# Pooling mixer of the first layer: weights applied to the raw residual, token averages as banded TensorE products, residual loaded in four parts

### What does this kernel compute?

```python
def rms_norm(x, g):
    xf = x.astype(jnp.float32)
    y = xf * lax.rsqrt(jnp.mean(xf * xf, axis=-1, keepdims=True) + EPS)
    return (y * g.astype(jnp.float32)).astype(x.dtype)

def pool_mixer(h, w_groups, scale):          # POOL_WINDOWS = (2, 4, 8, 16), 4 groups of 256 channels
    ...
    for gi, w in enumerate(POOL_WINDOWS):
        c = cs[:, :, gi]
        lag = jnp.pad(c, ((0, 0), (w, 0), (0, 0)))[:, :L]
        cnt = jnp.minimum(pos, float(w))[None, :, None]
        outs.append((c - lag) / cnt - hg[:, :, gi])
    p = jnp.stack(outs, axis=2).astype(h.dtype)
    y = jnp.einsum('blgc,gcd->blgd', p, w_groups).reshape(B, L, D_MODEL)
    return y * scale
```

### What does the change do?

The gain is multiplied into the residual (`gained`) while the squares are being taken. TensorE multiplies this with the pooling weights and leaves tokens on the partitions: four outputs of 128 tokens by 512 channels, and one for the last 32 tokens. ScalarE copies them out of PSUM, times the root of each token, which now is a column (`token_sums`). The averages less the token itself are then one product per chunk with banded matrices, which GpSimd and VectorE build at the start (`opening`, `within`), in three pieces of 143, 128 and 16 columns. VectorE takes the results out with the pooling scale, where ScalarE did before, and does so behind its low parts; ScalarE squares them. The second high part of the first gate and up tile moves behind three of ScalarE's copies. GpSimd sums six chunks of squares ahead of the mixer and four behind it, where TensorE took each chunk. The residual comes in four transfers; some tables come later in the load order. TensorE gets 14 filler products at the start and 8 ahead of the first gate and up products. The transfer of the third gate and up tile waits for the five token outputs in place of the last pooled product.

```diff
@@ -93,7 +93,7 @@
-SUMMED = {"ffnpre0": 6, "ffnpost0": 7, "pre1": 6, "mixpost1": 7, "ffnpre1": 6, "ffnpost1": 7,
+SUMMED = {"mixpre0": 6, "mixpost0": 4, "ffnpre0": 6, "ffnpost0": 7, "pre1": 6, "mixpost1": 7, "ffnpre1": 6, "ffnpost1": 7,
           "norm1": 6, "norm2": 7, "ple": 6, "final": 6}
@@ -142,6 +142,14 @@
 GATE_AT = [(0, ML_H + ML_D), (ML_H, ML_D), (ML_H + ML_D, ML_H + ML_D), (2 * ML_H + ML_D, ML_D)]
+BLOCK = 32
+LAST = T - BLOCK
+REACH = P + max(WINDOWS) - 1
+U_BANK = (0, 2, 4, 1, 3)
+POOL_BANK = (0, 2, 4, 5)
+HS_PARTS = 4
@@ -256,9 +264,11 @@
         take = carve()
-        hp = take(KD, PADT + T)
-        win = take(2 * len(WINDOWS), 2, PADT + T)
-        pooled = take(KD, T)
+        gained = take(KD, T)
+        by_tokens = take(2, D)
+        by_last = take(256)
+        within = take(len(WINDOWS), P)
+        opening = take(len(WINDOWS), REACH)
         brow = take(3 * P)
@@ -367,7 +377,9 @@
-            return mix[:, c, :] if name in ("pre1", "norm1", "ple") or name.startswith("ffnpre") else sq[:, (SQ0[name] + c) % 4, :]
+            if name == "mixpost0":
+                return gained[:, c, :]
+            return mix[:, c, :] if name in ("mixpre0", "pre1", "norm1", "ple") or name.startswith("ffnpre") else sq[:, (SQ0[name] + c) % 4, :]
@@ -458,9 +470,11 @@
         def _(sp_):
-            sp_.dma_start(hs[:, :, :], a["hT"]).then_inc(sem("hs_loaded"), 16)
-            sp_.dma_start(vec[:, :], a["vec"]).then_inc(sem("consts_loaded"), 16)
-            sp_.dma_start(cst[:, :], a["cst"]).then_inc(sem("consts_loaded"), 16)
+            for i in range(HS_PARTS):
+                part = slice(i * KD // HS_PARTS, (i + 1) * KD // HS_PARTS)
+                sp_.dma_start(hs[:, part, :], a["hT"][:, part, :]).then_inc(sem(f"hs_loaded{i}"), 16)
+                if i == 0:
+                    sp_.dma_start(vec[:, :], a["vec"]).then_inc(sem("vec_loaded"), 16)
@@ -494,28 +508,33 @@
-            def stream(name, before_third=None):
+            def stream(name, before_third=None, before_second=None):
                 size = dict((x, z) for x, _, z in STREAM)[name]
 ...
                 for i in range(min(SLOTS, n)):
+                    if i == 1 and before_second:
+                        before_second()
                     if i == 2 and before_third:
 ...
             stream("w_pool")
-            sp_.dma_start(row[:, :], a["row"]).then_inc(sem("tables_loaded"), 16)
-            sp_.dma_start(relb[:, :], a["rel_bias"]).then_inc(sem("tables_loaded"), 16)
-            sp_.dma_start(rw[:, :, :], a["rw"]).then_inc(sem("tables_loaded"), 16)
-            sp_.dma_start(sgw[:, :, :], a["sgw"]).then_inc(sem("tables_loaded"), 16)
+            sp_.dma_start(cst[:, :], a["cst"]).then_inc(sem("consts_loaded"), 16)
+            sp_.dma_start(relb[:, :], a["rel_bias"]).then_inc(sem("consts_loaded"), 16)
+            def tables():
+                sp_.dma_start(row[:, :], a["row"]).then_inc(sem("tables_loaded"), 16)
+                sp_.dma_start(rw[:, :, :], a["rw"]).then_inc(sem("tables_loaded"), 16)
+                sp_.dma_start(sgw[:, :, :], a["sgw"]).then_inc(sem("tables_loaded"), 16)
 ...
-            stream("w_gu0", store_bias)
+            stream("w_gu0", store_bias, tables)
             kv = a["w_kv"].rearrange("a p (k n) -> (a p) k n", n=3 * P)
@@ -583,27 +602,6 @@
-        def pool_groups(eng, chain, groups, done):
-            for g in groups:
-                eng.wait_ge(sem("h_ready"), 2 * g + 2)
-                eng.wait_ge(sem("filled"), 3)
-                if g == groups[0]:
-                    eng.wait_ge(sem("consts_loaded"), 32)
-                cur, lo, w, k = hp[:, 2 * g:2 * g + 2, :], 0, 1, 0
-                while w < WINDOWS[g]:
-                    new = win[:, 2 * g + k % 2, :, :]
-                    chain(eng.tensor_tensor(new[:, :, lo + w:], cur[:, :, lo + w:], cur[:, :, lo:PADT + T - w], ALU.add))
-                    cur, lo, w, k = new, lo + w, 2 * w, k + 1
-                h = hp[:, 2 * g:2 * g + 2, PADT:]
-                p = pooled[:, 2 * g:2 * g + 2, :]
-                inv = C("invcnt", PADT, at=g * PADT).unsqueeze(1).to_broadcast([P, 2, PADT])
-                fix = win[:, 2 * g + k % 2, :, 0:PADT]
-                chain(eng.tensor_scalar(p[:, :, PADT:], cur[:, :, 2 * PADT:], 1.0 / w, None, ALU.mult))
-                chain(eng.tensor_tensor(p[:, :, PADT:], p[:, :, PADT:], h[:, :, PADT:], ALU.subtract))
-                chain(eng.tensor_tensor(fix, cur[:, :, PADT:2 * PADT], inv, ALU.mult))
-                eng.tensor_tensor(p[:, :, 0:PADT], fix, h[:, :, 0:PADT], ALU.subtract).then_inc(sem(done), 1)
         def residual_add(eng, k, cols, c):
@@ -675,9 +673,17 @@
             pool.memset(nones[:, :], -1.0).then_inc(sem("filled"), 1)
-            pool.memset(hp[:, :, 0:PADT], 0.0).then_inc(sem("filled"), 1)
+            for g, w in enumerate(WINDOWS):
+                ins = pool.memset(opening[:, g, :], 1.0 / w)
+            chain(ins)
+            chain(pool.affine_select(out=opening, in_=opening, compare_op=ALU.is_ge, fill=0.0, base=0,
+                                     pattern=[[0, len(WINDOWS)], [1, REACH]], channel_multiplier=-1))
+            for g, w in enumerate(WINDOWS):
+                ins = pool.affine_select(out=opening[:, g, :], in_=opening[:, g, :], compare_op=ALU.is_ge, fill=0.0, base=w - 1,
+                                         pattern=[[-1, REACH]], channel_multiplier=1)
+            ins.then_inc(sem("filled"), 1)
             pool.memset(brow[0:NH, :], NEG).then_inc(sem("brow_ready"), 1)
-            whole = mix[:, 0:2, :].rearrange("p a b -> p (a b)").bitcast(I32)
+            whole = by_tokens[:, 0, :].bitcast(I32)
             pool.iota(whole[:, 0:2 * P], pattern=[[1, 2 * P]], base=0, channel_multiplier=0)
@@ -689,13 +695,14 @@
+            sum_chunks(pool, "mixpre0", T)
             pool.wait_ge(sem("consts_loaded"), 32)
-            pool.wait_ge(sem("tables_loaded"), 64)
+            pool.wait_ge(sem("tables_loaded"), 48)
             pool.tensor_tensor(sgw[:, :, :], sgw[:, :, :], C("sgumask").unsqueeze(1).to_broadcast([P, SG, P]), ALU.mult)\
 ...
-            pool_groups(pool, chain, (0, 1), "p_pool")
+            sum_chunks(pool, "mixpost0", T)
             sum_chunks(pool, "ffnpre0", T)
@@ -941,22 +948,39 @@
             act.preload_act_table_set("natural_log_exp_and_others")
-            act.wait_ge(sem("hs_loaded"), 16)
-            for c in range(KD):
+            for c in range(KD):
+                act.wait_ge(sem(f"hs_loaded{c * HS_PARTS // KD}"), 16)
                 square(act, "mixpre0", c, hs[:, c, :], T)
-            rsqrt(act, chain, "mixpre0", D, T)
-            for x in halves("w_gu0", 0, PIECE):
-                split_hi(act, "w_gu0", *x)
+            split_hi(act, "w_gu0", *halves("w_gu0", 0, PIECE)[0])
+            act.wait_ge(sem("sq_used"), SQ0["mixpre0"] + KD)
+            chain(act.activation(r_of("mixpre0")[:, 0:3], ps[:, 6, 0:3], ACT.Ln, scale=1.0 / D, bias=EPS))
+            r = r_of("mixpre0")
+            act.activation(r[:, 0:3], r[:, 0:3], ACT.Exp, scale=-0.5).then_inc(sem("r_ready"), 1)
+            act.wait_ge(sem("r_ready"), 1)
+            act.wait_ge(sem("filled"), 5)
+            def leave(n):
+                act.wait_ge(sem("u_psum"), n + 1)
+                bank = U_BANK[n]
+                if bank == 4:
+                    dst, src, col = by_last, ps[:, bank, 0:256], 2
+                else:
+                    col, pair = bank // 2, bank % 2
+                    dst, src = by_tokens[:, col, pair * 512:(pair + 1) * 512], ps[:, bank, :]
+                act.activation(dst, src, ACT.Copy, scale=r[:, col:col + 1]).then_inc(sem("u_ready"), 1)
+            for n in range(3):
+                leave(n)
+            split_hi(act, "w_gu0", *halves("w_gu0", 0, PIECE)[1])
+            for n in range(3, 5):
+                leave(n)
             act.wait_ge(sem("brow_psum"), 1)
 ...
             act.activation(brow[0:NH, P:2 * P], ps[0:NH, 7, 0:P], ACT.Copy).then_inc(sem("brow_ready"), 1)
-            act.wait_ge(sem("filled"), 5)
-            for c in range(KD):
-                act.wait_ge(sem("mix_psum"), c + 1)
-                act.activation(mix[:, c, :], ps[:, c % 4, 0:T], ACT.Copy, scale=V("pool_scale", c))\
-                   .then_inc(sem("mix_ready"), 1)
-                square(act, "mixpost0", c, ps[:, c % 4, 0:T], T, scale=V("pool_scale", c))
+            for c in range(KD):
+                act.wait_ge(sem("mix_ready"), c + 1)
+                square(act, "mixpost0", c, mix[:, c, :], T)
             rsqrt(act, chain, "mixpost0", D, T)
@@ -1260,11 +1284,11 @@
-        def stay_busy(pe, bank, n):
-            weights, moving = cst[:, 0:P // 2].bitcast(BF16), cst[:, 0:SEQ].bitcast(BF16)
+        def stay_busy(pe, bank, n, of=cst):
+            weights, moving = of[:, 0:P // 2].bitcast(BF16), of[:, 0:min(SEQ, of.shape[1])].bitcast(BF16)
             for _ in range(n):
```

(101 more changed lines are left out.)

### What did one profiled run look like?

The page is one execution under the profiler, slowest core; times in us unless marked ns, Lnnn a source line. Parts: engine busy times, 40 slices in busy tenths (PEclk is TensorE's granted clock), DMA queues, the critical chain, the costliest instruction groups (busy, mean ns, idle before and its releaser), DMA issues.

```text
span 1015.8 us, 16586 instructions
## 1 busy us (share of the span) xinstructions
PE 953.5 (94%) x6776; PEld 792.7 (78%) x6776; DVE 537.5 (53%) x931; ACT 415.0 (41%) x691; POOL 202.7 (20%) x261
## 2 busy tenths in 40 slices
PE   4799999999889999999999999988899999999986
PEld 2699999998777899999998999768745545554465
DVE  4765455436966565555448638764632333233266
ACT  4443433435755644344346546743211111111172
POOL 5233333112000433333112412202100000000013
PEclk8799999999998999999999999999899999999998
DMA  7424463448802425533564431118459999999911
GB/s 305 165 85 178 190 227 114 160 164 220 209 31 84 166 85 206 207 139 134 205 226 167 166 127 51 47 54 336 207 216 419 417 420 422 421 422 420 420 66 42
DMA packets 36781, 211.75 MB, mean 208 GB/s; under 512 B 2529, under 2 KB 16113, under 8 KB 17521
## 3 DMA queue, kind: packets, MB, share of 16 engines
q1 hardware_dynamic: 36720, 210.91, 54.5%
HBM read 209.83 MB, written 1.07 MB: 208 GB/s over the span
## 4 chain that ended last, share of the span: by engine, by line
PE 83%; DVE 10%; ACT 3%; POOL 2%; issue 2%; DMA 1%; DVEq 0%; POOLq 0%; ACTq 0%
PE ps L1366 48%; PE ps L1786 11%; PE ps L1800 6%; PE ps L1809 3%; PE ps L1358 2%; DVE mix L1931 2%; PE ps L1758 2%; PE ps L1759 1%; DVE hs L611 1%; PE ps L1293 1%; DVE wl L802 1%; PE ps L1386 1%; PE ps L1301 1%; PE ps L1744 1%; PE ps L1727 1%
## 5 line engine op out<-in xcount | busy, mean ns | idle before, releaser
L802 DVE TENSOR_TENSOR wl<-ring,wh 128x2048 fp32r<-128x2048 f32 (+3 forms) x104 | 205.9, 1981 | 174.6 <-ACT wh L792 174.5
L792 ACT ACTIVATE wh<-ring 128x2048 fp32r<-128x2048 f32 (+3 forms) x104 | 172.3, 1660 | 257.2 <-PE ps L1366 254.9
L1366 PE MATMUL ps<-xh,wh 128*128 128x256 f32 (+3 forms) x600 | 170.0, 283 | 2.3 <-DVE wl L802 1.3
L1366 PE MATMUL ps<-xh,wl 128*128 128x256 f32 (+3 forms) x600 | 168.3, 281 | 0.0
L1366 PE MATMUL ps<-xl,wh 128*128 128x256 f32 (+3 forms) x600 | 168.3, 280 | 0.0
L1366 PEld LDWEIGHTS ps<-xh,wh 128*128 128x128 f32 (+3 forms) x600 | 110.3, 184 | 3.9 <-DVE wl L802 1.5
L1366 PEld LDWEIGHTS ps<-xh,wl 128*128 128x128 f32 (+3 forms) x600 | 110.3, 184 | 0.1
L1366 PEld LDWEIGHTS ps<-xl,wh 128*128 128x128 f32 (+3 forms) x600 | 110.3, 184 | 0.0
L1366 PE MATMUL ps<-acth,wh 128*128 128x272 f32 (+1 forms) x352 | 100.4, 285 | 0.0
L1366 PE MATMUL ps<-acth,wl 128*128 128x272 f32 (+1 forms) x352 | 100.1, 284 | 0.0
L1366 PE MATMUL ps<-actl,wh 128*128 128x272 f32 (+1 forms) x352 | 99.9, 284 | 0.0
(11 more groups left out here) (433 smaller groups left out, 1931.3 us busy)
## 6 DMA issues: line engine op xcount, KB each, us to landing
wring<-in_w_eg SPq DMA_DIRECT2D x32, 2048.0 KB, 13.4
ring<-in_w_gu SPq DMA_DIRECT2D x22, 2048.0 KB, 7.5
wring<-in_w_ed SPq DMA_DIRECT2D x16, 2048.0 KB, 12.0
ring<-in_w_dn SPq DMA_DIRECT2D x16, 1408.0 KB, 6.0
ring<-in_w_z SPq DMA_DIRECT2D x7, 2048.0 KB, 7.7
ring<-in_w_out SPq DMA_DIRECT2D x4, 1152.0 KB, 5.1
ring<-in_w_q SPq DMA_DIRECT2D x8, 512.0 KB, 6.3
ring<-in_w_o SPq DMA_DIRECT2D x8, 512.0 KB, 15.6
```

What stands on the lines that cost most here:

```text
L792: ins = act.activation(to, src, ACT.Copy)
L802: ins = dve.tensor_tensor(to, src, h.bitcast(F32), ALU.subtract)
L1366: ins = mm(o, p, q, start=first and n == 0, stop=last and n == 2)
```

### How fast was the old version?

| | before |
|---|---|
| median of 3 runs | 1018.13 us (1017.79 to 1020.28) |
| profiled execution, its own time | 1017.53 us |
| its span in the profile | 1015.8 us |
| TensorE busy | 953.5 us (94%) |
| VectorE busy | 537.5 us (53%) |
| ScalarE busy | 415.0 us (41%) |
| GpSimd busy | 202.7 us (20%) |
| chain that ended last | TensorE 83%, VectorE 10%, ScalarE 3%, GpSimd 2% |
| mean granted clock of TensorE | 0.977 of full speed |

### What happened to the run time?

Run time stayed within half a per cent, down by 0.46%.

| | before | after |
|---|---|---|
| median of 6 runs | 1019.12 us (1016.97 to 1021.03) | 1014.02 us (1013.19 to 1016.52) |
| ratio to before, 95% interval | | 0.9954 (0.9941 to 0.9968) |
| profiled execution, its own time | 1017.53 us | 1016.52 us |
| its span | 1015.8 us | 1014.8 us |
| first gate product | 43.47 us | 36.30 us |

The kernel became faster by 0.3 to 0.6%, some 5 us, where 11.5 us had been forecast (1006.6 us, range 1002 to 1012). The profiled execution of the changed kernel is the slowest of its six.

The account below looks back on a forecast made before the run. The prediction took a serial start before the first gate product as the bound. That product 10.5 us earlier plus 1 to 1.5 us from fillers made about 11.5 us together, giving 1006.6 us, range 1002 to 1012 us.

Parts of the forecast that it names:

- The start bounds what the change can give: Before the first gate product at 43.47 us: a serial start; whatever it gives up should come off the total.
- way to a slower end: Later weight loads collide or extra TensorE work sits at half clock, gate product no earlier: about 1022 us; slower had chance 0.02.
- The first set of products ends near 22 us: TensorE's 24 products of 256 columns, about 10.5 us, after token sums ending near 18.5 us; cold clock about 2 us.
- VectorE starts to empty banks near 25.4 us: Before taking out the averages, VectorE must finish two low splits at 2.28 us each, so it starts near 25.4 us.
- What follows takes some 7 us to the gate product: Eight chunks, last square, sum, root, residual and high part: some 7 us, first gate product near 32.5 to 33 us.
- The fillers give back 1 to 1.5 us of the gate stage: Filler products ahead of the first gate product may hold the clock, giving back 1 to 1.5 of 9.95 us there.
- The gain of the start reaches the end in full: From the first gate product the chain stays on TensorE almost to the end, so the start's gain comes off the total.

### Why was the prediction right in direction and too large in size?

The main cause of the gain of 5.1 us by the medians is a shorter start: the pooling products no longer wait for the first norm and for GpSimd's doubling adds (they begin at 10.76 and not at 28.17 us), and the first gate product came 7.2 us earlier (36.30 against 43.47 us in the profiled executions). The forecast of 11.5 us was too large in three places. The first gate product was put 10.5 us earlier; the gate stage behind it gave nothing of the forecast 1 to 1.5 us; and some 2 us of the start's gain didn't reach the end. A second set of six runs gave 3.9 us (ratio 0.996, 0.9934 to 0.9985). Over the traces the plain weight products begin at 57.65 to 58.79 us before and 51.25 to 51.72 us after.

**The start bounds what the change can give: right.** Removing the normalised copy, the doubling adds and the wait of the products for the norm took time off the end. The forecast's way to a slower end, later weight loads that collide, didn't come: the two series of 1488 plain products took 186.83 and 174.79 us in the first trace of either kernel, and the expert stage 236.65 us before and 236.66 us after.

**The first set of products ends near 22 us: nearly right, by two errors that cancel.** The pooling weights were put at 8 us and landed at 10.72. The 24 products, the token sums and the slow first products were put at 14 us together and took 12.4 (10.76 to 23.12 us). The eight products of the last 32 tokens, whose weights are 32 columns each, took 1.00 us together at full clock, where eight of the others took 3.65. They go in turn to four different groups of 32 output rows. The Trainium skill, TensorE: Matmul & The Clock Gate, section "Part 3: Packing small matmuls — row/col tiling", says that such products run side by side in the array; the trace agrees, with 0.125 us each.

**VectorE starts to empty banks near 25.4 us: right in its path, and in its number in part by luck**, at 25.62 us. The token sums, put at 18.5 us, ended at 19.48 us. ScalarE's root, put at 0.9 us, and its first three copies, put at 1.8 us, took 1.95 us together (19.51 to 21.46 us), as the root now covers three columns: 0.17 and 0.20 us for its two steps. The two differences nearly cancel.

**What follows takes some 7 us to the gate product: this step failed, with 10.7 us (25.62 to 36.30).** It took TensorE's averages, three short products for each chunk of channels with a banded matrix of weights, by their 287 columns, which at 0.46 us for 272 columns come to 0.48 us a chunk. They took 0.98 us at a granted clock of 1.00, and VectorE, which takes the results out of PSUM, waited 0.48 us for each chunk from the fourth to the seventh. The 143-column product took 0.44 us where one behind a 128-row sum took 0.24, and the 16-column product 0.32. Only the latter uses 32 rows of its operands. With it on all 128 rows it took 0.13 us, the product behind it 0.34, and a chunk 0.69 us. So 0.29 us of a chunk is the change between 32 and 128 rows. The other 0.21 us above the columns fit a weight load that a product of 16 columns is too short to hide: the product behind it took 0.34 us, where one behind a full sum took 0.24. No run tested that part by itself. The same skill page, section "LDWEIGHTS (loading the stationary operand)", says a 32-row weight load takes as long as a 128-row one; the trace agrees (0.29 us with 32 rows and 0.30 us with 128, for the two records of a product).

That price alone isn't the 3.7 us that the step was short. With full rows the way from the token sums to the gate product fell only from 16.8 to 16.1 us, since ScalarE's and VectorE's splits of the second half of the first weight tile stood right behind. With these moved back as well it took 15.5 us, through GpSimd's sums of squares. With those sums put on TensorE it took 16.0 us, TensorE being busy without a pause. The prediction summed TensorE up to 22 us and then followed ScalarE and VectorE; the queue that ended last was TensorE's own, 8 chunks of 0.98 us and five sums (0.66 and 2.04 us) from 23.1 to 33.8 us. It was never added up behind the first set, and other queues stand so close that lifting three limits in turn shortened this way by no more than 1.3 us.

**The fillers give back 1 to 1.5 us of the gate stage: wrong.** Eight filler products ahead of the gate products were to hold the clock. The stage, from the first gate product to the first plain one, took 15.32 us before with a clock of 0.62 in its first 4.5 us, 15.42 us with the fillers and a clock of 1.00, and 15.35 us with those eight fillers left out, where the clock stood at 1.00 as well. VectorE paces it: it applies the norm and adds the residual for eight chunks (34.7 to 44.5 us, 1.22 us each) and then makes the low parts. While GpSimd sums squares, a residual add of VectorE takes 0.90 to 1.05 us and not 0.44. The Trainium skill, SBUF — State Buffer, section "SBUF: two separate sides", says that VectorE and GpSimd share a port pair that one of them holds for a whole instruction; the doubled adds beside GpSimd's agree.

**The gain of the start reaches the end in full: it didn't, in the profiled execution by 2.3 us up to the expert stage (2.26 us of lead left there for 4.59 us at 640 us), and another 2.5 us had gone in the attention layer; a last 1.3 us went in the stores at the end.** The three stretches that lost ahead of the expert stage hold the same work and had a lower granted clock: 0.92 against 0.95, 0.88 against 0.92, 0.89 against 1.00. The length of the routing stage goes by it in every trace: 13.7 us at 1.00, 14.9 to 15.1 us at 0.89, 17.2 to 17.4 us at 0.70 or 0.71. Which one an execution gets differs from one to the next in both kernels: the changed kernel, profiled again, took 13.71 us, and the kernel before took 13.72, 13.71 and 17.25 us in three traces. The Trainium skill, TensorE: Matmul & The Clock Gate, section "What's actually happening", says that the clock's control runs free of the program and that the same kernel therefore varies from run to run; the traces agree, as the three of the kernel before have both 13.7 and 17.25 us for this stage.

The stores differ otherwise: SyncE issues the eight of them in 3.99 to 4.00 us in all three traces of the kernel before and in 4.50 to 5.40 us in all seven of the changed kernel and its variants, one issue taking 0.98 to 1.87 us. From the first issue to the end of the span that is 0.6 us more on average (6.9 against 6.4 us). It came with the change each time; why isn't shown.

**What stays open** is why the changed kernel more often has the lower clock around the last mixer. From the first plain product to the end it and its variants take 961.4 us on average over seven traces, and the kernel before 959.4 us over three. Of these 2.0 us the stores are 0.6. Around the last mixer and its routing the seven take 58.3 and the three 55.9 us on average, 2.3 us more; only one of the seven (55.5 us) is shorter than the longest of the three (57.3 us). Against that the kernel before lost 2.6 us in one of its traces, in 1488 plain products (177.36 against 174.79 us) at full clock with no wait shown. The runs point the same way: with 160 fillers at the start, plain products at 59.19 us and all else as changed, the kernel took 1.003 of before (1.0013 to 1.0046), though the start explains only 0.4 to 1.5 us of the 3.1 us. The traces show no more work around the last mixer, VectorE's busy time being the same to 0.1 us, only the lower clock. Seven traces and three can't tell whether that is chance or drawn by the change.

### What carries over to other kernels?

When work moves from several engines onto one, add up that engine's whole queue to the end of the stage, not only the part ahead of the next hand-over: here that sum had been left out. The queues behind it were so close that taking some 2 us off TensorE (seven chunks of 0.29 us) gave 0.75 us. Price a small product by its weight load and by whether it changes the rows that the array uses, not by its columns, and if zeros allow it, let it take all rows. A gain at the start of a program with pauses later on is worth its size only within the scatter of the clock in those pauses, which here was up to 3.6 us for one stage; compare traces up to the last instruction, since the output stores at the very end took 0.6 us more with the change.

### What did the runs show of the hardware that was not expected?

- A float32 product with 32 operand rows between products with 128 rows cost 0.32 us for 16 columns, against 0.13 us with 128 rows, and made the next one 0.1 us longer (0.44 against 0.34 us).
- Eight products with 32-column weights, sent in turn to four groups of output rows, took 1.00 us together; eight with 128-column weights and the same 256 columns took 3.65 us.
- The first eight products of the changed kernel, the array having paused since 4.4 us, took between 5.20 and 6.77 us in executions of the same head, and 3.46 us where fillers ran right up to them. The profile shows a granted clock of 0.63 to 0.70 in the three of them with 5.29 to 5.73 us, and 1.00 in those with 5.20, 6.58 and 6.77 us, so it doesn't settle what held the latter.
- In one execution 1488 products took 1.5% longer than in all others at a granted clock of 1.00.
- One of the eight issues of the output's stores took 0.98 to 1.87 us in each of seven traces of the changed kernel and its variants, and none more than 0.47 us in three of the kernel before, though the stores are the same.
